# Gates and branch projections of a second block turned token-major: 8-core fused two-block kernel on Trainium2

## The chip, the cores and the metric

The kernel runs on all 8 cores of one Trainium2 chip. Each core makes the output of its own 128 of 1024 tokens, and every core reads all the weights. The time is the device time of the slowest core, in microseconds. Three runs took 493.60, 516.34 and 516.92 us, median 516.34; the profiled execution took 493.26 us.

## The reference

Two blocks follow each other on x of shape (1, 1024, 1024). The first (attention, a state-space branch, an MLP) is not touched. The second, in short:

```python
h = _rmsnorm(x, norm_g)
p = h @ w_in
(u, v, z_a, x_b, b_g, c_g, z_b, x_c, z_c, g_a, g_b, g_c) = jnp.split(p, ...)
y_a = (_gmlp_branch(u, v, ln_g, ln_b, w_s, b_s) * silu(z_a)) @ w_pa
y_b = (_shortconv_branch(x_b, b_g, c_g, conv_w, conv_b) * silu(z_b)) @ w_pb
y_c = (_pool_branch(x_c, w_pool, pool_scale) * silu(z_c)) @ w_pc
merged = sigmoid(g_a) * y_a + sigmoid(g_b) * y_b + sigmoid(g_c) * y_c
return _rmsnorm(x + merged @ w_o, final_g)
```

The three gates g_a, g_b, g_c are 1024 columns each of h @ w_in (1024 x 1024 weights each); w_pa, w_pb and w_pc are 512 x 1024, w_o is 1024 x 1024. All is float32.

## The kernel before

The program is written by hand for each engine, with semaphores between them. The weights come as "panels" of 128 partitions x 2048 f32 values (1 MB) in one array; a panel has 16 blocks of 128x128. `PANEL_RUNS` gives their order: for the second block cx, bx, v2, cz, bc, pw (the pool branch's weights, a quarter of a panel and the rest zeros), bb, bz, au, az, then ga, gb, gc (four panels each), cp, bp, ap (two each) and w3 (four, the output projection). They pass through a ring of six slots, `raw`. SyncE issues them in this order, each as soon as the panel six places before has been used: `panel(p)` (L461) waits for `tile_done` to reach the piece of work that last reads it. One load of the final gain as a broadcast row, `fin` (L528), stands in that queue ahead of the first gc panel.

`WORK` (L72 on) lists TensorE's pieces of work in order. Each has a PSUM bank (eight, taken in turn), `begin` waits for that bank's earlier eviction, and `end` counts up `tile_done`.

Most projections are *feature-major*: `wide` (L553, its matmul at L559) holds a 128x128 block of weights stationary and streams the 128 own tokens (or 144 with the halo of 16) past it. A panel is then 16 f32 matmuls of 128 columns. Three places work otherwise. `v2` (L826) is *token-major*: 128 tokens stationary, 512 weight columns streaming, f32. The first block's u and the output projection w3 are token-major in *three fp32r passes*: the f32 weights and the activations are both split in a high part (rounded to fp32r, a Copy on ScalarE) and a low part (value minus high part, a subtraction on VectorE), and high x high, high x low and low x high are added up, each as one fp32r matmul 512 columns wide.

For w3 the split panels are made in halves of 1024 columns: `w_high` (ScalarE, L1148) and `w_low` (VectorE, L1488) write `WH` and `WL`, which have four half slots each; `half_free` makes ScalarE wait until TensorE has used the half that lay there.

The order in the second block on TensorE: cx, mean square, bx, v2, cz, bc, pw, sg, bb, bz, au, az, ga, gb, gc, then the branch projections cp (input PY, pooled branch), bp (CV, short convolution), ap (UA, gated MLP), eight identity matmuls that put the residual x2 into the two output banks (L862), and w3 (L875, L876, L879). ScalarE evicts each gate tile with a sigmoid (L1120) into `GT`; VectorE multiplies each branch tile by its gate and sums into `M` (L1509 to L1516), feature-major, which is what w3 needs as its stationary operand; `MH` (ScalarE, L1160) and `ML` (VectorE, L1498) are its two parts. Behind w3 come a mean square on ScalarE, the root on GpSimd, the scaling on VectorE and the store.

Of the kernel before, what the change touches and what calls it, by code (L numbers as in the profile page):

```python
# [11 lines left out]
P = 128  # L12
CORES = 8
SEQ, D = 1024, 1024
# [51 lines left out]
SPLIT = [("w3", i) for i in range(4)]  # L66
# [95 lines left out]
for _n, _c in (("bb", 2), ("bz", 2), ("au", 2), ("az", 2), ("ga", 4), ("gb", 4), ("gc", 4)):  # L162
    for _i in range(_c):
        work((_n, _i), 1, (_n, _i))
for _n in ("cp", "bp", "ap"):
    for _i in range(4):
        work((_n, _i), 1, *(((_n, _i // 2),) if _i % 2 else ()))
# [35 lines left out]
def hybrid_kernel(nc, io, out):  # L203
# [4 lines left out]
    with ctx:  # L208
# [81 lines left out]
        GT = {n: then("G2" + n, [P, KD, OWN]) for n in "abc"}  # L290
        assert _place[0] <= 202, _place[0]
        fin = at("fin", [P, 2, W4], 118)
        M, MM = at("M", [P, KD, OWN], 72.5), at("MM", [P, 2, OWN], 90)
# [73 lines left out]
        vec_ready = {n: sem(f"{n}_vec") for n in "abc"}  # L367
        m2_ready, mh_ready, ml_ready = sem("m2_ready"), sem("m2_hi"), sem("m2_lo")
# [91 lines left out]
        def _(sp):  # L460
            def panel(p):  # L461
                if PREVIOUS[p] in (PANEL["u", 0], PANEL["u", 1]):
                    sp.wait_ge(wu_lo, KW * (PREVIOUS[p] + 1))
                elif PREVIOUS[p] is not None:
                    sp.wait_ge(tile_done, PANEL_END[PREVIOUS[p]])
                elif p >= FIRST:
                    filled(sp, ("u", TAU - 1))
                sp.dma_start(raw[:, SLOT[p], :], io["panels"][p]).then_inc(w_in[SLOT[p]], 16)
# [68 lines left out]
        def _(pe):  # L537
# [314 lines left out]
            for name, n in (("bb", 2), ("bz", 2), ("au", 2), ("az", 2), ("ga", 4), ("gb", 4), ("gc", 4)):  # L852
                project(name, n, False)
            for n, v in (("c", PY), ("b", CV), ("a", UA)):
                pe.wait_ge(vec_ready[n], 1)
                for i in range(4):
                    wide((n + "p", i), PANEL[n + "p", i // 2], 8 * (i % 2), KW, OWN, rows(v, 0, OWN))

            for n in range(2):
                begin(("w3", n))  # L860
                for k in range(4):
                    mm(psum(("w3", n))[:, k * P:(k + 1) * P], x2[:, 4 * n + k, HALO:N1], ident[:], start=(k == 0), stop=False,  # L862
                       skip_group_check=True)
            for n in range(2):
                dst = psum(("w3", n))
                for h in range(2):
                    p = PANEL["w3", 2 * n + h]
                    for j in range(2):
                        s = half_slot(p, j)
                        pe.wait_ge(w_lo, 2 * SPLIT_NO[p] + j + 1)  # L870
                        pe.wait_ge(mh_ready, 2 * h + j + 1)
                        hi, lo = (t[s][:].rearrange("p (b m) -> p b m", m=W4) for t in (WH, WL))
                        for k in range(2):
                            x = MH[:, 4 * h + 2 * j + k, :]
                            mm(dst, x, hi[:, k, :], start=False, stop=False, skip_group_check=True)  # L875
                            mm(dst, x, lo[:, k, :], start=False, stop=False, skip_group_check=True)  # L876
                        pe.wait_ge(ml_ready, 2 * h + j + 1)
                        for k in range(2):
                            last = mm(dst, ML[:, 4 * h + 2 * j + k, :], hi[:, k, :], start=False, stop=(h == 1 and j == 1 and k == 1),  # L879
                                      skip_group_check=True)  # L880
                        if j == 0:
                            last.then_inc(w_half, 1)
                    end(last, ("w3_part", n) if h == 0 else ("w3", n))

        @block.scalar
        def _(act):
# [236 lines left out]
            A(V2[:], psum(("v2", 0)), ACT.Gelu_apprx_tanh).then_inc(evicted[BANK["v2", 0]], 1)  # L1123
            for i in range(2):
                evict(("cz", i), CZ[:, 2 * i:2 * i + 2, :], ACT.Silu, OWN)
# [14 lines left out]
            for i in range(2):  # L1140
                evict(("au", i), UA[:, 2 * i:2 * i + 2, :], ACT.Gelu_apprx_tanh, OWN)
            for i in range(2):
                evict(("az", i), ZA[:, 2 * i:2 * i + 2, :], ACT.Silu, OWN)
            for n in "abc":
                for i in range(4):
                    evict(("g" + n, i), GT[n][:, 2 * i:2 * i + 2, :], ACT.Sigmoid, OWN)

# [6 lines left out]
            for n in range(2):  # L1154
                w_high(n, 0)
                w_high(n, 1)
            for i in range(4):
                sl = slice(2 * i, 2 * i + 2)
                act.wait_ge(m2_ready, i + 1)
                A(MH[:, sl, :], M[:, sl, :], ACT.Copy).then_inc(mh_ready, 1)  # L1160
            for n in range(2, 4):
                w_high(n, 0)
                w_high(n, 1)
# [5 lines left out]
        def _(dve):  # L1169
# [288 lines left out]

            all_freed(dve, "bx", 2)
# [23 lines left out]
            freed(dve, ("sg", 0))  # L1483
            all_freed(dve, "au", 2)
            link(TT(UA[:], UA[:], SG[:], ALU.mult))
            all_freed(dve, "az", 2)
            TT(UA[:], UA[:], ZA[:], ALU.mult).then_inc(vec_ready["a"], 1)
# [7 lines left out]
            def m_low(i):  # L1495
                sl = slice(2 * i, 2 * i + 2)
                dve.wait_ge(mh_ready, i + 1)
                TT(ML[:, sl, :], M[:, sl, :], MH[:, sl, :].bitcast(f32), ALU.subtract).then_inc(ml_ready, 1)  # L1498
            for n in "cba":
                if n == "a":  # L1500
                    for j in range(2):
                        w_low(0, j)
                        w_low(1, j)
                for i in range(4):
                    sl = slice(2 * i, 2 * i + 2)
                    filled(dve, (n + "p", i))
                    freed(dve, ("g" + n, i))
                    if n == "c":
                        TT(M[:, sl, :], tiles((n + "p", i), OWN), GT[n][:, sl, :], ALU.mult).then_inc(evicted[BANK[n + "p", i]], 1)  # L1509
                    else:  # L1510
                        TT(MM[:], tiles((n + "p", i), OWN), GT[n][:, sl, :], ALU.mult).then_inc(evicted[BANK[n + "p", i]], 1)
                        freed(dve, (n + "p", i))
                        if n == "b":
                            link(TT(M[:, sl, :], M[:, sl, :], MM[:], ALU.add))
                        else:
                            TT(M[:, sl, :], M[:, sl, :], MM[:], ALU.add).then_inc(m2_ready, 1)  # L1516
                            dve.wait_ge(m2_ready, i + 1)
                            if i:
                                m_low(i - 1)
            m_low(3)  # L1520
            for n in range(2, 4):
                w_low(n, 0)
                w_low(n, 1)
# [235 lines left out]
def panels(a):  # L1759
    w1, w2 = a["w_in"][0], a["w_in_2"][0]  # L1760
    q = w1[:, 0:512].reshape(D, KV, QG, HD).transpose(0, 2, 1, 3).reshape(D, 512)
    at = a["w_attn_branch"][0].reshape(KV, QG, HD, D).transpose(1, 0, 2, 3).reshape(512, D)
    pool = a["w_pool_2"][0].transpose(1, 0, 2).reshape(P, KW * P)
    pool = np.concatenate([pool, np.zeros((P, PAN - KW * P), np.float32)], axis=1)[None]

    def second(c, n=512):
        return blocks(w2[:, c:c + n])
    parts = {"u": whole_rows(w1[:, 768:1280]), "q": blocks(q), "kv": blocks(w1[:, 512:768]), "g": blocks(w1[:, 1280:]),
             "at": blocks(at), "gl": blocks(a["w_glu"][0]), "sb": blocks(a["w_ssm_branch"][0]), "wo": blocks(a["w_out"][0]),
             "fi": blocks(a["w_ff_in"][0]), "fo": blocks(a["w_ff_out"][0]), "v2": whole_rows(w2[:, A_V:A_V + 512]),  # L1770
             "cx": second(C_X), "cz": second(C_Z), "pw": pool, "bx": second(B_X), "bc": second(B_C), "bb": second(B_B),
             "bz": second(B_Z), "au": second(A_U), "az": second(A_Z), "ga": second(G_A, D), "gb": second(G_B, D),
             "gc": second(G_C, D), "cp": blocks(a["w_pc_2"][0]), "bp": blocks(a["w_pb_2"][0]), "ap": blocks(a["w_pa_2"][0]),
             "w3": np.concatenate([whole_rows(a["w_o_2"][0][:, n * W4:(n + 1) * W4]) for n in range(2)], axis=0)}
    return np.ascontiguousarray(np.concatenate([parts[name] for name, n in PANEL_RUNS], axis=0))
# [53 lines left out]
```

## Time and profile before

| | |
|---|---|
| median of the three runs | 516.34 us (493.60 to 516.92) |
| the profiled execution | 493.26 us |
| its span, slowest core | 491.6 us (cores 488.6 to 491.6) |
| TensorE busy | 465.9 us, 95% of the span |
| VectorE, ScalarE, GpSimd busy | 204.2, 136.1, 120.1 us |
| moved by DMA | 111.62 MB, mean 227 GB/s |

The span runs from the first to the last instruction of the slowest core. Busy times are sums over an engine's own instructions. PE is TensorE, PEld its weight loads, DVE VectorE, ACT ScalarE, POOL GpSimd, SP SyncE. An f32 matmul is recorded as two instructions, an fp32r matmul as one. All times below are of core 5 unless a row names another, in us from the start of the span.

### The profile page before, as it was taken

The page shows a single profiled execution, that of the slowest core. Times are in us where ns is not written, and L with a number is a line of the kernel's source. Part 1 is how long each engine was busy: PE and PEld are TensorE (multiplying, and loading weights), DVE is VectorE, ACT ScalarE, POOL GpSimd, SP SyncE. Part 2 cuts the span into 40 slices and gives each one's busy share as a digit, 9 for nine tenths or more (in the row PEclk, how much of TensorE's full clock was granted, in tenths as well). Part 3 has the DMA queues.
Part 4 walks back from the last instruction along what each step waited for, and adds up shares of the span by engine and source line. Part 5 has one row for each costly group of instructions (what it writes and reads, how often), then busy time and mean ns, then how long its engine had stood idle before and what let it go on. Part 6 is the DMA issues. An engine that isn't in the chain of part 4 may idle for free.

```text
span 491.6 us, 9955 instructions; the slowest of 8 cores (488.6 to 491.6 us)
## 1 busy us (share of the span) xinstructions
PE 465.9 (95%) x3686; PEld 440.3 (90%) x3686; DVE 204.2 (42%) x309; ACT 136.1 (28%) x272; POOL 120.1 (24%) x174
## 2 busy tenths in 40 slices
PE   0999999997999999999999999999999999999995
PEld 0778898996898999899999999998979999999994
DVE  3876997989995230622222000006254110000384
ACT  4846221785472413311111011102021023010322
POOL 2468998869980100100000000000000000000000
PEclk9999999999999899999999999999999999999999
DMA  7894138204389697367799887773697998998821
GB/s 211 279 311 179 37 129 301 85 3 172 99 85 317 202 365 252 114 230 279 262 253 336 305 283 267 267 259 115 229 291 258 335 307 293 275 353 306 299 95 44
DMA packets 24705, 111.62 MB, mean 227 GB/s; under 512 B 6507, under 2 KB 10452, under 8 KB 12500
## 3 DMA queue, kind: packets, MB, share of 16 engines
q1 hardware_dynamic: 23932, 110.34, 68.0%
q10 hardware_dynamic: 728, 0.65, 0.5%
q8 instruction: 32, 0.52, 0.5%
q14 instruction: 13, 0.11, 0.1%
HBM read 108.65 MB, written 1.15 MB: 223 GB/s over the span
## 4 chain that ended last, share of the span: by engine, by line
PE 81%; DVE 11%; DMA 2%; issue 2%; ACT 1%; DVEq 0%; SPq 0%; POOLq 0%; ACTq 0%
PE acc L559 47%; PE acc L806 13%; PE acc L619 3%; PE acc L622 3%; PE acc L625 3%; DMA raw<-in_panels 2%; PE acc L586 2%; PE acc L692 1%; PE acc L826 1%; PE acc L723 1%; DVE W L1340 1%; DVE tr L1339 1%; DVE W L1336 1%; PE acc L657 1%; DVE tr L1335 1%
## 5 line engine op out<-in xcount | busy, mean ns | idle before, releaser
L559 PEld LDWEIGHTS acc<-xh,raw 128*128 128x128 f32 x1280 | 149.7, 191 | 2.0 <-issue 2.0
L559 PE MATMUL acc<-xh,raw 128*128 128x128 f32 (+1 forms) x1280 | 150.6, 280 | 0.8 <-DVE xh L1412 0.8
L806 PE MATMUL acc<-HID,raw 128*128 128x144 f32 x512 | 63.2, 286 | 0.0
L806 PEld LDWEIGHTS acc<-HID,raw 128*128 128x128 f32 x512 | 62.9, 190 | 0.0
L559 PE MATMUL acc<-XN,raw 128*128 128x144 f32 x320 | 41.1, 289 | 0.5 <-DVE V L413 0.5
L559 PEld LDWEIGHTS acc<-XN,raw 128*128 128x128 f32 x320 | 40.1, 192 | 1.3 <-issue 1.3
L1183 DVE SCALAR_TENSOR_TENSOR MS<-acc,RM 128x144 f32<-128x144 f32 x2 | 0.6, 308 | 82.3 <-ACT RM L899 82.3
L619 PE MATMUL acc<-WUH,XPH 128*128 128x512 f32 x64 | 19.9, 432 | 11.6 <-ACT WUH L929 11.6
L1543 POOL TENSOR_TENSOR rstd<-rstd,half_neg 128x1 f32<-128x1 f32 x1 | 0.6, 563 | 119.9 <-DVE rstd L1525 119.9
L1543 POOL TENSOR_TENSOR lnr<-lnr,half_neg 128x1 f32<-128x1 f32 x1 | 0.6, 577 | 107.6 <-DVE lnr L1452 107.6
L619 PEld LDWEIGHTS acc<-WUH,XPH 128*128 128x128 f32 x64 | 12.5, 201 | 15.4 <-issue 13.1
L1085 ACT ACTIVATE SQ<-acc 128x288 f32<-128x288 f32 x8 | 3.3, 410 | 77.9 <-PE acc L806 58.8
L1424 DVE TENSOR_TENSOR R<-R,RH 128x288 f32<-128x288 f32 x16 | 7.3, 458 | 38.2 <-ACT R L1109 38.0
L1509 DVE TENSOR_TENSOR M<-acc,G2c 128x256 f32<-128x256 f32 x4 | 1.7, 425 | 47.7 <-PE acc L559 47.7
L1109 ACT ACTIVATE R<-acc 128x288 f32<-128x288 f32 x16 | 6.5, 409 | 51.5 <-PE acc L559 51.5
L622 PE MATMUL acc<-WUH,XPL 128*128 128x512 f32 x64 | 18.0, 404 | 0.0
L625 PE MATMUL acc<-WUL,XPH 128*128 128x512 f32 x64 | 18.0, 404 | 0.0
L559 PE MATMUL acc<-xg,raw 128*128 128x144 f32 x128 | 17.0, 289 | 1.0 <-DVE xg L1412 0.9
L559 PEld LDWEIGHTS acc<-xg,raw 128*128 128x128 f32 x128 | 16.0, 190 | 1.7 <-issue 1.7
L1201 DVE TENSOR_REDUCE sqs<-sq 128x128 f32<-128x1024 f32 x8 | 15.8, 1988 | 1.6 <-ACT sq L911 1.6
L559 PE MATMUL acc<-MG,raw 128*128 128x144 f32 x128 | 16.2, 286 | 0.0
L559 PEld LDWEIGHTS acc<-MG,raw 128*128 128x128 f32 x128 | 15.9, 190 | 0.0
(335 smaller groups left out, 736.3 us busy)
## 6 DMA issues: line engine op xcount, KB each, us to landing
raw<-in_panels SPq DMA_DIRECT2D x94, 1024.0 KB, 6.4
xp<-in_x_strided SPq DMA_DIRECT2D x8, 512.0 KB, 11.5
XN<-in_x_window SPq DMA_DIRECT2D x1, 1088.0 KB, 9.0
raw<-in_panels SPq DMA_DIRECT2D x2, 512.0 KB, 9.1
b_scr<-brow ACTq DMA_DIRECT2D x1, 612.0 KB
xres<-in_x_window SPq DMA_DIRECT2D x1, 576.0 KB, 7.0
wst<-in_w_s SPq DMA_DIRECT2D x1, 512.0 KB, 9.9
fin<-in_final_row SPq DMA_DIRECT2D x1, 512.0 KB, 9.4
```

The lines of the kernel that those rows point to most:

```text
L559: last = mm(tiles(key, n)[:, j, :], panel(p)[:, at_ + j * kb + k, :], x(k), start=(k == 0), stop=(k == kb - 1))
L586: last = mm(psum(key)[:, 0:n], ones[:], sq_[:, k, 0:n], start=(k == 0), stop=(k == KD - 1))
L619: mm(dst, XPH[:, t % 2, KW * h + k, :], halves(h, WUH)[:, k, :], start=(h == 0 and k == 0), stop=False)
L622: mm(dst, XPL[:, t % 2, KW * h + k, :], halves(h, WUH)[:, k, :], start=False, stop=False)
L625: last = mm(dst, XPH[:, t % 2, KW * h + k, :], halves(h, WUL)[:, k, :], start=False, stop=(h == 1 and k == KW - 1))
L657: last = mm(psum(("s", u), 2)[0:QT_ROWS, o:o + SPAN], QT[hp, j, n * QT_ROWS:(n + 1) * QT_ROWS], KT[hp, n * QT_ROWS:n * QT_ROWS + SPAN], st ...
L692: last = mm(psum(("vt", 0))[:, n * P:(n + 1) * P], XN[:, k, t0:t0 + P], panel(p)[:, KD + k, :], start=(k == 0), stop=(k == KD - 1))
L723: last = mm(psum(("v", i))[:, j * P:(j + 1) * P], ET[:, a, g2].rearrange("p r n -> p (r n)"), U[:, 2 * a + g2, :], start=True, stop=True)
L806: last = mm(tiles(("fo", i), N1)[:, j, :], panel(p)[:, k, :], HID[:, BLOCKS * h + k, :], start=(h == 0 and k == 0), stop=(h == 1 and k == ...
L1109: A(R[i % 2][:], tiles(("fi", i), N1), ACT.Relu).then_inc(evicted[BANK["fi", i]], 1)
L1201: nc.vector.reduce_sum(sqs[:, t % 2, :], sq[:, t % 2].rearrange("p k h -> p h k"), AX.X).then_inc(x_summed, 1)
L1424: link(TT(R[i % 2][:], R[i % 2][:], over_k(RH[:], 2, N1), ALU.mult))
```

## The change

- `SPLIT` now holds the twelve gate panels ahead of the four of w3, and all sixteen pass through `w_high` and `w_low`.
- The gates' weights are laid out as whole rows of 512 columns per k block. TensorE makes each gate in two tiles of 512 columns, token-major, in three fp32r passes, through a new `half_panel` that w3 uses too. For it the normalised input is split once, into `X2H` (ScalarE, after v2's eviction) and `X2L` (VectorE, after the layer norm).
- The branch projections are token-major too, in plain f32: two tiles of 512 columns each, four matmuls a tile.
- `GT` and `M` are token-major; products and sums are two operations of 512 columns where there were four of 256. `M` is then turned back by eight 128x128 transposes on TensorE (`merged_turned`), the first four ahead of the identity matmuls, the others behind them; `MH` and `ML` are made from PSUM.
- SyncE loads over a split panel once its low halves are made (`w_lo`), not once TensorE has used it.
- Of the pool panel only the 512 used columns are loaded.

```diff
-SPLIT = [("w3", i) for i in range(4)]
+SPLIT = [(name, i) for name in ("ga", "gb", "gc", "w3") for i in range(4)]
...
+                elif PREVIOUS[p] in SPLIT_NO:
+                    sp.wait_ge(w_lo, 2 * (SPLIT_NO[PREVIOUS[p]] + 1))
...
+                n = KW * P if p == PANEL["pw", 0] else PAN
+                sp.dma_start(raw[:, SLOT[p], 0:n], io["panels"][p][:, 0:n]).then_inc(w_in[SLOT[p]], 16)
...
+            def half_panel(dst, p, h, j, hi_of, lo_of, first, last_one, lo_wait=None):
+                s = half_slot(p, j)
+                pe.wait_ge(w_lo, 2 * SPLIT_NO[p] + j + 1)
+                hi, lo = (t[s][:].rearrange("p (b m) -> p b m", m=W4) for t in (WH, WL))
+                for k in range(2):
+                    x = hi_of[:, 4 * h + 2 * j + k, :]
+                    mm(dst, x, hi[:, k, :], start=first and k == 0, stop=False, skip_group_check=True)
+                    mm(dst, x, lo[:, k, :], start=False, stop=False, skip_group_check=True)
+                if lo_wait is not None:
+                    pe.wait_ge(lo_wait, 2 * h + j + 1)
+                for k in range(2):
+                    last = mm(dst, lo_of[:, 4 * h + 2 * j + k, :], hi[:, k, :], start=False, stop=last_one and k == 1,
+                              skip_group_check=True)
+                if j == 0:
+                    last.then_inc(w_half, 1)
+                return last
...
             for n, v in (("c", PY), ("b", CV), ("a", UA)):
                 pe.wait_ge(vec_ready[n], 1)
-                for i in range(4):
-                    wide((n + "p", i), PANEL[n + "p", i // 2], 8 * (i % 2), KW, OWN, rows(v, 0, OWN))
+                for m in range(2):
+                    p = PANEL[n + "p", m]
+                    begin((n + "p", m))
+                    panel_in(pe, p)
+                    for k in range(KW):
+                        last = mm(psum((n + "p", m)), v[:, k, :], panel(p, KW)[:, k, :], start=(k == 0), stop=(k == KW - 1))
+                    end(last, (n + "p", m))
+            def merged_turned(m):
+                begin(("mt", m))
+                pe.wait_ge(m2_ready, m + 1)
+                for k in range(4):
+                    f = slice((4 * m + k) * P, (4 * m + k + 1) * P)
+                    last = nc.tensor.transpose(psum(("mt", m))[:, k * P:(k + 1) * P], M[:, f], ident[:])
+                end(last, ("mt", m))
...
+            A(X2H[:], xh2[:, :, HALO:N1], ACT.Copy).then_inc(x2h_ready, 1)
...
+            for i in range(2):
+                evict(("au", i), UA[:, 2 * i:2 * i + 2, :], ACT.Gelu_apprx_tanh, OWN)
+                w_high(0, i)
+            for i in range(2):
+                evict(("az", i), ZA[:, 2 * i:2 * i + 2, :], ACT.Silu, OWN)
+                w_high(1, i)
+            for t in range(5):
+                w_high(2 * t + 2, 0)
+                w_high(2 * t + 2, 1)
+                w_high(2 * t + 3, 0)
+                gate_out(t)
+                w_high(2 * t + 3, 1)
+            gate_out(5)
...
+            TT(X2L[:], xh2[:, :, HALO:N1], X2H[:].bitcast(f32), ALU.subtract).then_inc(x2l_ready, 1)
...
+            link(TT(UA[:], UA[:], SG[:], ALU.mult))
+            w_low(0, 0)
+            w_low(0, 1)
+            all_freed(dve, "az", 2)
+            TT(UA[:], UA[:], ZA[:], ALU.mult).then_inc(vec_ready["a"], 1)
+            for n in range(1, 12):
+                w_low(n, 0)
+                w_low(n, 1)
...
+                        TT(M[:, half], M[:, half], MM[:], ALU.add).then_inc(m2_ready, 1)
+                        dve.wait_ge(m2_ready, m + 1)
+                        if m == 0:
+                            w_low(12, 0)
+                            w_low(12, 1)
```

## Rows read from the trace of the kernel before

**Rows 1.** The page, busy us (share of the span) and instructions:
```profile
PE 465.9 (95%) x3686; PEld 440.3 (90%) x3686; DVE 204.2 (42%) x309; ACT 136.1 (28%) x272; POOL 120.1 (24%) x174
```
**Rows 2.** The chain that ended last: start us, us, what:
```profile
380.00 93.10 PE acc L559 x832
473.11 1.79 PE acc L862 x16
...
485.90 0.60 ACT X3Q L1166
```
**Rows 3.** Waits from 340 to 492 us, one of ScalarE's: us in total, times, longest:
```profile
ACT G2b L1120 <- PE acc L559: 12.8, 4, 3.2
```
**Rows 4.** Stretches: length, busy us of each engine, PEclk, DMA share, GB/s:
```profile
375.00:380.00 5.00, 5.00 (x51) 4.71 (x49) 3.43 (x10) 1.19 (x4) 0.00 (x0) 1.00 0.64 216
...
420.00:425.00 5.00, 5.00 (x47) 5.00 (x46) 0.00 (x0) 0.38 (x1) 0.00 (x0) 1.00 1.02 215
425.00:430.00 5.00, 5.00 (x47) 5.00 (x47) 0.00 (x0) 0.38 (x1) 0.00 (x0) 1.00 0.99 346
...
408.85:451.40 42.55, 42.55 (x384) 42.55 (x383) 0.69 (x1) 5.89 (x13) 0.00 (x0) 1.00 0.92 307
...
472.80:485.80 13.00, 13.00 (x67) 10.76 (x66) 8.71 (x14) 6.15 (x10) 0.00 (x0) 1.00 0.01 1
```
**Rows 5.** Timeline: start us, us, engine, line, operation, idle before:
```profile
412.44 1.28 ACT L1120 ACT_TABLE_LOAD   x1 [3.17 <-PE acc L559]
...
423.18 0.38 ACT L1120 ACTIVATE G2a<-acc 128x256 f32<-128x256 f32 x1 [3.19 <-PE acc L559]
426.75 0.38 ACT L1120 ACTIVATE G2b<-acc 128x256 f32<-128x256 f32 x1 [3.19 <-PE acc L559]
...
451.39 7.23 PEld L559 LDWEIGHTS acc<-PY,raw 128*128 128x128 f32 x64
...
472.83 1.87 PEld L862 LDWEIGHTS acc<-ident,x 128*128 128x128 f32 x16
```
**Rows 6.** Timeline, the output projection's start and two half panels:
```profile
472.85 0.42 ACT L1160 ACTIVATE MH<-M 128x256 fp32r<-128x256 f32 x1 [6.52 <-DVE M L1516]
...
477.26 0.19 PEld L875 LDWEIGHTS acc<-WH,MH 128*128 128x128 f32 x1
...
478.62 0.19 PEld L875 LDWEIGHTS acc<-WH,MH 128*128 128x128 f32 x1
```
**Rows 7.** Timeline, the `v2` product and what follows it:
```profile
356.07 7.03 PE L826 MATMUL acc<-raw,xh 128*128 128x512 f32 x16
...
362.94 15.15 PE L559 MATMUL acc<-xh,raw 128*128 128x128 f32 x128
```
**Rows 8.** Timeline, 32 transposes of 128x128 in the first block:
```profile
88.22 3.53 PEld L700 LDWEIGHTS acc<-ident,UT 128*128 128x128 f32 x32
```
**Rows 9.** Timeline, VectorE ahead of the gates:
```profile
374.27 0.46 DVE L1463 TENSOR_TENSOR BX<-acc,BX 128x288 f32<-128x288 f32 x1 [4.82 <-PE acc L559]
...
381.77 0.69 DVE L1475 TENSOR_TENSOR PY<-PY,CZ 128x512 f32<-128x512 f32 x1 [0.38 <-DVE CV L1471]
```
**Rows 10.** The splitting of w3's panels, timeline and then by form (mean ns):
```profile
460.64 2.00 ACT L1153 ACTIVATE WH<-raw 128x1024 fp32r<-128x1024 f32 x2 [8.50 <-DMA raw<-in_panels]
...
467.26 4.63 DVE L1493 TENSOR_TENSOR WL<-raw,WH 128x1024 fp32r<-128x1024 f32 x4 [0.17 <-DVE M L1514]
...
L1493 DVE TENSOR_TENSOR WL<-raw,WH 128x1024 fp32r<-128x1024 f32 x8 | 9.3, 1220 | 0.7 <-ACT WH L1153 0.5 <-DVE M L1514 0.2
```
**Rows 11.** Stretch 425 to 445 us of core 4, then of core 5, columns as rows 4:
```profile
425.00:445.00 20.00, 20.00 (x181) 20.00 (x181) 0.00 (x0) 1.92 (x5) 0.00 (x0) 1.00 0.93 304
...
425.00:445.00 20.00, 20.00 (x181) 20.00 (x181) 0.00 (x0) 2.30 (x6) 0.00 (x0) 1.00 0.99 345
```
**Rows 12.** Panel loads from 380 to 470 us, and their issue on the timeline:
```profile
DMA to landing us min/median/max: 5.2/6.5/9.7
...
398.14 18.20 SPq L468 DMA_DIRECT2D raw<-in_panels  x6
```

More of the change, by code:

```diff
@@ L161 @@
 work(("sg", 0))
-for _n, _c in (("bb", 2), ("bz", 2), ("au", 2), ("az", 2), ("ga", 4), ("gb", 4), ("gc", 4)):
-    for _i in range(_c):
+for _n in ("bb", "bz", "au", "az"):
+    for _i in range(2):
         work((_n, _i), 1, (_n, _i))
+for _n in ("ga", "gb", "gc"):
+    for _i in range(2):
+        work((_n + "_part", _i), 0, (_n, 2 * _i))
+        work((_n, _i), 1, (_n, 2 * _i + 1))
 for _n in ("cp", "bp", "ap"):
-    for _i in range(4):
-        work((_n, _i), 1, *(((_n, _i // 2),) if _i % 2 else ()))
+    for _i in range(2):
+        work((_n, _i), 1, (_n, _i))
+for _i in range(2):
+    work(("mt", _i))
 for _i in range(2):
@@ L289, in hybrid_kernel @@
         PO, PY = then("PO", [P, KW, OWN]), then("PY", [P, KW, OWN])
-        GT = {n: then("G2" + n, [P, KD, OWN]) for n in "abc"}
-        assert _place[0] <= 202, _place[0]
+        GT = {n: then("G2" + n, [P, D]) for n in "abc"}
+        assert _place[0] <= 172, _place[0]
         fin = at("fin", [P, 2, W4], 118)
-        M, MM = at("M", [P, KD, OWN], 72.5), at("MM", [P, 2, OWN], 90)
+        M, MM = at("M", [P, D], 72.5), at("MM", [P, W4], 90)
+        X2H, X2L = at("X2H", [P, KD, OWN], 48, f32r), at("X2L", [P, KD, OWN], 52, f32r)
         MH, ML = at("MH", [P, KD, OWN], 76.5, f32r), at("ML", [P, KD, OWN], 80.5, f32r)
@@ L851, in _ @@
             end(last, ("sg", 0))
-            for name, n in (("bb", 2), ("bz", 2), ("au", 2), ("az", 2), ("ga", 4), ("gb", 4), ("gc", 4)):
-                project(name, n, False)
+            for name in ("bb", "bz", "au", "az"):
+                project(name, 2, False)
+            def half_panel(dst, p, h, j, hi_of, lo_of, first, last_one, lo_wait=None):
[14 more added lines that the diff above has]
+                return last
@@ new lines, in _ @@
+            pe.wait_ge(x2h_ready, 1)
+            pe.wait_ge(x2l_ready, 1)
+            for name in ("ga", "gb", "gc"):
+                for n in range(2):
+                    begin((name, n))
+                    for h in range(2):
+                        for j in range(2):
+                            last = half_panel(psum((name, n)), PANEL[name, 2 * n + h], h, j, X2H, X2L, h == 0 and j == 0,
+                                              h == 1 and j == 1)
+                        end(last, (name + "_part", n) if h == 0 else (name, n))
@@ L863, in _ @@
                        skip_group_check=True)
+            merged_turned(1)
             for n in range(2):
@@ L868, in _ @@
                     for j in range(2):
-                        s = half_slot(p, j)
-                        pe.wait_ge(w_lo, 2 * SPLIT_NO[p] + j + 1)
                         pe.wait_ge(mh_ready, 2 * h + j + 1)
[L872 to L882, printed above, removed]
+                        last = half_panel(dst, p, h, j, MH, ML, False, h == 1 and j == 1, ml_ready)
                     end(last, ("w3_part", n) if h == 0 else ("w3", n))
@@ L1139, in _ @@
                 evict(("bz", i), BZ[:, 2 * i:2 * i + 2, :], ACT.Silu, OWN)
[L1140 to L1146, printed above, removed]
             def w_high(n, j):
@@ L1153, in w_high, with gate_out @@
                 A(WH[half_slot(p, j)][:], raw[:, SLOT[p], j * HALF:(j + 1) * HALF], ACT.Copy).then_inc(w_hi, 1)
-            for n in range(2):
+            for i in range(2):
[4 more added lines that the diff above has]
+                w_high(1, i)
+            def gate_out(t):
+                name, m = "g" + "abc"[t // 2], t % 2
+                filled(act, (name, m))
+                A(GT["abc"[t // 2]][:, m * W4:(m + 1) * W4], psum((name, m)), ACT.Sigmoid).then_inc(evicted[BANK[name, m]], 1)
+            for t in range(5):
[5 more added lines that the diff above has]
+            gate_out(5)
+            for n in range(12, 14):
                 w_high(n, 0)
                 w_high(n, 1)
[L1157 to L1161, printed above, removed]
+            for m in range(2):
+                filled(act, ("mt", m))
+                for j in range(2):
+                    i = 2 * m + j
+                    A(MH[:, 2 * i:2 * i + 2, :], psum(("mt", m))[:, 2 * j * P:2 * (j + 1) * P].rearrange("p (k t) -> p k t", k=2),
+                      ACT.Copy).then_inc(mh_ready, 1)
+            for n in range(14, 16):
                 w_high(n, 0)
@@ L1482, in _ @@
             TT(CV[:], CV[:], BZ[:], ALU.mult).then_inc(vec_ready["b"], 1)
[L1483 to L1487, printed above, removed]
             def w_low(n, j):
@@ L1520, in _ @@
-            m_low(3)
-            for n in range(2, 4):
+            freed(dve, ("sg", 0))
+            all_freed(dve, "au", 2)
+            link(TT(UA[:], UA[:], SG[:], ALU.mult))
[6 more added lines that the diff above has]
+                w_low(n, 1)
+            for n in "cba":
+                for m in range(2):
+                    half = slice(m * W4, (m + 1) * W4)
+                    filled(dve, (n + "p", m))
+                    freed(dve, ("g" + n, m))
+                    if n == "c":
+                        TT(M[:, half], psum((n + "p", m)), GT[n][:, half], ALU.mult).then_inc(evicted[BANK[n + "p", m]], 1)
+                        freed(dve, (n + "p", m))
+                        continue
+                    TT(MM[:], psum((n + "p", m)), GT[n][:, half], ALU.mult).then_inc(evicted[BANK[n + "p", m]], 1)
+                    freed(dve, (n + "p", m))
+                    if n == "b":
+                        link(TT(M[:, half], M[:, half], MM[:], ALU.add))
+                    else:
+                        TT(M[:, half], M[:, half], MM[:], ALU.add).then_inc(m2_ready, 1)
[3 more added lines that the diff above has]
+                            w_low(12, 1)
@@ L1522, in _ @@
+            w_low(13, 0)
+            for m in range(2):
+                dve.wait_ge(mh_ready, 2 * m + 2)
+                for j in range(2):
+                    i = 2 * m + j
+                    TT(ML[:, 2 * i:2 * i + 2, :], psum(("mt", m))[:, 2 * j * P:2 * (j + 1) * P].rearrange("p (k t) -> p k t", k=2),
+                             MH[:, 2 * i:2 * i + 2, :].bitcast(f32), ALU.subtract).then_inc(ml_ready, 1)
+            w_low(13, 1)
+            for n in range(14, 16):
                 w_low(n, 0)
@@ L1764, in panels, with halves @@
     pool = np.concatenate([pool, np.zeros((P, PAN - KW * P), np.float32)], axis=1)[None]
+    def halves(w):
+        return np.concatenate([whole_rows(w[:, n * W4:(n + 1) * W4]) for n in range(2)], axis=0)
     def second(c, n=512):
@@ L1771, in panels @@
              "cx": second(C_X), "cz": second(C_Z), "pw": pool, "bx": second(B_X), "bc": second(B_C), "bb": second(B_B),
-             "bz": second(B_Z), "au": second(A_U), "az": second(A_Z), "ga": second(G_A, D), "gb": second(G_B, D),
-             "gc": second(G_C, D), "cp": blocks(a["w_pc_2"][0]), "bp": blocks(a["w_pb_2"][0]), "ap": blocks(a["w_pa_2"][0]),
+             "bz": second(B_Z), "au": second(A_U), "az": second(A_Z), "ga": halves(w2[:, G_A:G_A + D]),
+             "gb": halves(w2[:, G_B:G_B + D]), "gc": halves(w2[:, G_C:G_C + D]), "cp": halves(a["w_pc_2"][0]),
+             "bp": halves(a["w_pb_2"][0]), "ap": halves(a["w_pa_2"][0]),
              "w3": np.concatenate([whole_rows(a["w_o_2"][0][:, n * W4:(n + 1) * W4]) for n in range(2)], axis=0)}
```

27 lines of the change are left out of this document (4 added, 23 removed).

## Prediction

> **What bounds the kernel now.** I read the shares first: TensorE is busy 95% of the span, VectorE 42%, ScalarE 28% [rows 1]. The chain that ended last says where: from 380.00 us on it is one unbroken run of 832 f32 matmul records for 93.1 us, then the identity matmuls, then the fp32r passes, and behind the last of them only the mean square, the root and the scaling, from 485.90 on [rows 2]. The list of waits names ScalarE and VectorE waiting for TensorE, and TensorE for nobody [rows 3]. So until the last matmul the order of TensorE is the time, and each column it no longer streams is a gain unless its weights come late. Here the second thing to see is the DMA: in the gates' stretch the engines' share is 0.92, and from 425 to 430 us it is 0.99 with TensorE busy all of the 5 us [rows 4]. The change speeds the consumer up just there.
>
> **Gates.** Now 12 panels, each 16 matmuls, each recorded twice (one record per half of the f32 value): 384 records between the start at 408.85 and the first record of the pooled branch at 451.39 [rows 4, 5], 42.5 us; by the distance of two sigmoid evictions it is 3.57 us a panel [rows 5], so 42.9 us. I take 42.7. After: 24 half panels of 6 fp32r matmuls, 512 wide. The output projection does exactly this today: a half panel starts every 1.36 us (477.26 to 478.62) [rows 6]. 24 times 1.36 is 32.7 us. **Minus 10.0 us.**
>
> **Branches.** The title speaks of three passes for them; the diff leaves operands and panels plain f32, only the shape turns: 24 matmuls 512 wide for 96 matmuls 128 wide. Now they are 451.39 to 472.83, 21.4 us [rows 5]. The `v2` product has the new form: 8 matmuls, 16 records, from 356.07 to 362.94, 6.87 us [rows 7]; three times that is 20.6 us. **Minus 0.8 us.**
>
> **Turning the merged sum.** Eight transposes are new. 32 of this form take 3.53 us of weight loads in the first block [rows 8], 0.11 us each, so 0.9 us, all on TensorE's path, since nothing beside it can start earlier. Are they waited for? Let T be the end of the last branch matmul. The sum's first half is added from T-3.4 (product and addition 0.69 each, as the 512-wide one in [rows 9]) to T-2.0; then VectorE makes two low halves at 1.16 us each (four in 4.63) [rows 10], until T+0.4 (0.1 of signal with it); product and addition of the second half end at T+1.9. TensorE meanwhile turns the first half (0.44) and runs the eight identity matmuls (1.8 us) [rows 2]: it comes to the second turn at T+2.2, 0.3 us after its operand. ScalarE's high parts (0.42 each [rows 6]) are hidden; the first low part stands behind another 1.16 us of VectorE and is ready at T+3.8, TensorE wants it at T+3.6: 0.2 us. **Plus 1.1 us.** If that 0.3 us of cover is gone, the difference appears one for one.
>
> **Splitting the gates' weights** adds 24 operations of 1.00 us to ScalarE (two in 2.00) and 24 of 1.16 us to VectorE [rows 10]. Beside 32.7 us of matmuls that is 24 us plus six 512-wide sigmoids of 0.6 us (as the one such operation in [rows 2]) on ScalarE, and 27.8 us on VectorE, idle here today (0.69 us busy) [rows 4]. Cover: four half slots, so a slot freed by TensorE must be refilled in three half panels, 4.1 us; ScalarE, VectorE and a signal need 2.4. Only at the start is it tight: the first sigmoid comes with its 1.28 us table load [rows 5] ahead of the eighth half, which is then ready some 0.2 us late. **Plus 0.2 us.** The split of x2 (128x1024 too: 1.0 us on ScalarE, 1.2 on VectorE) falls behind the layer norm; queued behind it on VectorE are the `bc` products, before which it waits 4.8 us for TensorE now [rows 9]: nothing, and 1.2 us on them, not on TensorE, if that cover is gone. For a Copy between two Gelu evictions the rows show no table load either way; it is bounded by 0 and 2.6 us (two loads) on a ScalarE that is idle 3.2 us before each eviction, so I take 0.
>
> **Weights arriving.** One panel is 1.049 MB; at 2.72 us each the gates ask for 385 GB/s. What the trace gives when saturated: cores 4 and 5, a pair, got 304 and 345 GB/s at shares of 0.93 and 0.99 [rows 11]; that is 649 together, some 325 a core, 3.2 us a panel. Core 5 alone at 345 would be 3.04; core 4's 304 is 3.45. Panels land 6.5 us after issue [rows 12]. Issues stand at 398.14, then every 3.57 (six in 18.2 us) [rows 12], the third of them the fifth gate panel: issued 405.3, landed 411.8. From there back to back: the next seven panels at 3.2, and the final gain, which is between them; it costs 1.9 us for the 0.65 MB that 420 to 425 us moved less than 425 to 430, and 1.5 for its own 0.52 MB [rows 4], 3.4 us. The twelfth gate panel lands at 411.8+22.4+3.4 = 437.6. TensorE wants its first half at 408.85 + 22×1.36 = 438.8, less the 2.4 us of splitting: 436.4. **Plus 1.2 us**; the bounds by the same sum are 0 (3.04 us a panel, landing 436.3) and 3.1 (3.45, landing 439.5). Slots are free in time, since splitting now releases them, not TensorE: 2 to 3 us earlier each. The queue's order is unchanged, and the final gain sits one release earlier in time. Behind the gates the branches take one panel per 3.43 us, which 3.2 sustains.
>
> The Trainium skill (HBM Reference, Specifications) gives about 358 GB/s a core when both cores of a pair stream. By that rule a panel is an estimated 2.93 us, the weights are never late, and the sum would be 1.2 us lower. The saturated rows do not reach it: 649 GB/s for the pair.
>
> **The pool panel** drops 0.79 MB around 375 us, where the share was 0.64 and TensorE busy throughout [rows 4]: 0, and up to 0.5 us of earlier backlog, inside the range.
>
> **The sum.** -10.0 - 0.8 + 1.1 + 0.2 + 1.2 = -8.3 us. The profiled execution took 493.26 us (span 491.6, 1.7 around it), so **485.0 us**. That stands beside the lowest of the three runs, 493.60; the median of the three, 516.34, is 23 us above both, and nothing in this profile has its price, so range and chances are on the profiled execution's scale. No change is distinguished within about 2%, 9.9 us: 483.4 to 503.1.
>
> **Rivals.**
> 1. *The DMA never bites.* For: core 5 drew 345 GB/s beside its pair. Against: with core 5 at 0.99 the pair stood at 649. -9.5 us, 483.8; with a start of the ring that costs nothing and 42.9 for the old gates, 483.3. Chance 0.22. The 358 GB/s of the Trainium skill (HBM Reference, Specifications) would put the time here.
> 2. *The weights pace all of the gates.* Every core reads faster at the same time, and the slowest core sets the time. At 3.45 us a panel the stall is 3.1, 486.9; at 3.57, the pace at which the present gates take panels and so the least that the DMA sustained, the last one lands at 440.3 (3.9 late) and the branches lose six times 0.14: 488.5. For: share 1.00 and the slowest core's 304. Chance 0.25.
> 3. *The half slots become the bound, and it is slower than before.* One mechanism: VectorE's low half must be done before TensorE may touch the half panel. Its price is 24 times what it exceeds 1.36 us. It decides at 1.75 us a half: then the gates take 42 us and the gain is gone; at 2.0 us they take 48 and the time is about 498. Against: the longest mean in the trace is 1.22 us, while the DMA ran [rows 10]. For: never was it made 24 times in a row beside a saturated DMA. Chance 0.06.
> 4. *It does not do what it says.* If the fp32r pitch did not hold beside loading panels (the 13 us of [rows 6] had a DMA share of 0.01 [rows 4]), half panels of 1.6 us would leave -2.5 us: 491. Chance 0.05.
>
> The forecast itself (484 to 486.5) has 0.42. **Range 481.5 to 490.5**: below, rival 1 with a gain of 1.5 us for the pool panel and the earlier frees; above, rival 2 to its end; rivals 3 and 4 lie mostly outside. Faster by over 2% needs under 483.4: half of rival 1 and some tenths of the forecast's low side, 0.28. Slower by over 2% is the far part of rival 3, 0.03. Within 2%: 0.69.
>
> **What would show it.** A half panel every 1.36 us from the start of the gates, and PE waiting (for VectorE's low parts, these for ScalarE, these for the raw panel's DMA) only at the last three or four gate panels, 1 to 2 us in all, with DMA share 1.00: step right. No such wait: rival 1. Waits at every panel from the sixth on: rival 2. Low halves above 1.36 us each, ScalarE waiting for no DMA: rival 3. Branch stretch of 20.6 us; about 14 us from its end to the last matmul, 13.0 now [rows 5, 4]. The forecast is wrong if the gates' stretch comes out under 32 or over 37 us, or if TensorE waits at the second turn.

## The result

The changed kernel is a little faster, and measurably so. Three executions took 486.92, 487.26 and 488.06 us, those of the kernel before 492.0 and 493.6; their ratio is 0.9891, 95% interval 0.9843 to 0.9938. Repeated (485.73, 486.67 and 491.39 us) beside ten executions of before (mean 493.40), it was 0.9892 (0.9827 to 0.9956). That is 5.4 us. The profiled execution took 486.92 us with a span of 484.9; 485.0 had been forecast, 1.9 us too low. (A die of the chip at times runs at a granted clock of some 0.93 instead of 0.99, and takes some 4 to 5% longer; all times and all mean spans here leave such executions and such cores out.)

The page after, busy us (share of the span) and instructions, against [rows 1]:

```profile
PE 458.1 (94%) x3310; PEld 413.3 (85%) x3310; DVE 231.6 (48%) x324; ACT 159.4 (33%) x291; POOL 119.5 (25%) x174
```

TensorE's sum fell by 7.8 us, VectorE's rose by 27.4 and ScalarE's by 23.3: the 24 low and high halves, as costed. TensorE still bounds, but no longer alone: the chain below passes through ScalarE and VectorE too.

The chain that ended last, core 4 (start us, us, what), against [rows 2]. Ahead of the branches it now passes through other engines:

```profile
417.97 1.06 ACT WH L1191
419.12 1.24 DVE WL L1548
420.50 0.47 PE acc L873
...
444.05 20.60 PE acc L900 x48
464.65 0.44 PE acc L909 x4
465.09 1.79 PE acc L916 x16
466.96 0.64 PE acc L909 x4
467.68 0.39 ACT MH L1217
468.13 0.43 DVE ML L1584
468.69 0.70 PE acc L878 x2
...
479.02 0.60 ACT X3Q L1224
```

One reads here: the branches (L900) are 20.60 us, as forecast. From the end of the branches to the final square (L1166 before, L1224 now) it is 479.02 - 464.65 = 14.37 us, where [rows 2] give 485.90 - 473.11 = 12.79: **+1.6 us**, forecast +1.1. And TensorE waits for VectorE, VectorE for ScalarE, within the gates (420.50, 419.12) and at the first low part of the merged sum (468.13 to 468.69).

The gates are the rest. By core, from their first matmul record to the branches' first (us), in the first profile of the changed kernel (e1 to e4 expect by another mark, some 0.4 us shorter):

| core | 0 | 1 | 2 | 3 | 4 | 5 | 6 | 7 | mean |
|---|---|---|---|---|---|---|---|---|---|
| gates | 35.7 | 33.4 | 35.0 | 34.2 | 33.6 | 33.4 | 33.6 | 34.8 | 34.2 |

Before, they were 42.9 us (12 panels of some 3.57 us, [rows 5]). Cores now differ by 2.3 us. On core 0, the latest, the waits between 407 and 444 us were (us in total, times, longest):

```profile
ACT WH L1191 <- DMA raw<-in_panels: 4.8, 4, 1.7
PE acc L873 <- DVE WL L1548: 1.3, 3, 0.6
```

The first of the four ends at 428.49 us, so they stand at the last four gate panels:

```profile
428.49 2.01 ACT L1191 ACTIVATE WH<-raw 128x1024 fp32r<-128x1024 f32 x2 [1.72 <-DMA raw<-in_panels]
```

Core 1, the other of its pair, has no wait for a panel at all and one of 0.3 us for VectorE. Cores 0 and 1 in the stretch 418 to 438 us (columns as in [rows 4]), and in the five microseconds of it in which they differ most:

```profile
418.00:438.00 20.00, 18.86 (x80) 14.66 (x81) 15.83 (x14) 14.14 (x16) 0.00 (x0) 1.00 0.93 312
420.00:425.00 5.00, 5.00 (x24) 4.14 (x23) 4.85 (x5) 4.42 (x5) 0.00 (x0) 1.00 0.69 234
...
418.00:438.00 20.00, 20.00 (x90) 16.57 (x89) 17.76 (x16) 15.96 (x18) 0.00 (x0) 1.00 1.00 348
420.00:425.00 5.00, 5.00 (x24) 4.14 (x23) 4.81 (x5) 4.19 (x6) 0.00 (x0) 1.00 0.99 388
```

One core got 312 GB/s, the other 348; over the 20 us that is 0.7 MB. Between 420 and 425 us alone core 0 moved 0.8 MB less; its final gain's load, issued at 412.19, landed 12.6 us later, and its DMA engines were busy for 0.69 of those five microseconds only. That the other core of the pair took the bandwidth away is not shown. In two other pairs both cores got the same 304 and 305 GB/s, with gates of 35.0 and 34.2 us in one and 33.6 and 34.8 in the other; and core 4, at 352, was no earlier than core 5 at 308 (33.6 and 33.4).

The time of a program on eight cores is that of its slowest, and that is not always the core with the latest weights. In this profile it is core 4 (span 484.9 us): its gates take 33.6 us, but start at 410.3, those of core 0 (484.5 us) at 407.9. The cores start their gates between 406.6 and 410.3 us; why they differ so early stays open.

### The profile page after: what moved, and what is told of

It reads as the page before. It is cut to its first block, busy times and chain, and to the rows that moved or that the text cites. A ratio compares the mean times of both kernels' runs of the same rounds, so it can differ in the third digit from the quotient of the medians.

```text
span 484.9 us, 9283 instructions; the slowest of 8 cores (481.3 to 484.9 us)
## 1 busy us (share of the span) xinstructions
PE 458.1 (94%) x3310; PEld 413.3 (85%) x3310; DVE 231.6 (48%) x324; ACT 159.4 (33%) x291; POOL 119.5 (25%) x174
## 4 chain that ended last, share of the span: by engine, by line
PE 80%; DVE 12%; issue 3%; DMA 3%; ACT 2%; DVEq 0%; SPq 0%; POOLq 0%; ACTq 0%
PE acc L570 34%; PE acc L817 13%; PE acc L900 4%; PE acc L630 3%; PE acc L636 3%; PE acc L633 3%; PE acc L878 3%; PE acc L873 3%; PE acc L874 3%; DMA raw<-in_panels 3%; PE acc L597 2%; PE acc L703 2%; PE acc L837 1%; PE acc L734 1%; DVE W L1398 1%
## 5 line engine op out<-in xcount | busy, mean ns | idle before, releaser
L570 PE MATMUL acc<-xh,raw 128*128 128x144 f32 (+1 forms) x896 | 107.8, 282 | 0.8 <-DVE xh L1470 0.8
L570 PEld LDWEIGHTS acc<-xh,raw 128*128 128x128 f32 x896 | 106.8, 191 | 2.0 <-issue 2.0
L570 PE MATMUL acc<-XN,raw 128*128 128x144 f32 x320 | 40.9, 288 | 0.4 <-DVE V L421 0.4
L1548 DVE TENSOR_TENSOR WL<-raw,WH 128x1024 fp32r<-128x1024 f32 x32 | 38.0, 1223 | 5.9 <-ACT WH L1191 4.8
L1191 ACT ACTIVATE WH<-raw 128x1024 fp32r<-128x1024 f32 x32 | 33.0, 1055 | 22.7 <-DMA raw<-in_panels 19.4
L630 PE MATMUL acc<-WUH,XPH 128*128 128x512 f32 x64 | 20.1, 429 | 11.1 <-ACT WUH L972 10.9
L873 PE MATMUL acc<-WH,X2H 128*128 128x512 f32 x48 | 19.0, 397 | 0.3 <-DVE WL L1548 0.3
L874 PE MATMUL acc<-WL,X2H 128*128 128x512 f32 x48 | 18.7, 390 | 0.0
## 6 DMA issues: line engine op xcount, KB each, us to landing
fin<-in_final_row SPq DMA_DIRECT2D x1, 512.0 KB, 12.2
```

What stands on the lines that cost most here:

```text
L570: last = mm(tiles(key, n)[:, j, :], panel(p)[:, at_ + j * kb + k, :], x(k), start=(k == 0), stop=(k == kb - 1))
L630: mm(dst, XPH[:, t % 2, KW * h + k, :], halves(h, WUH)[:, k, :], start=(h == 0 and k == 0), stop=False)
L873: mm(dst, x, hi[:, k, :], start=first and k == 0, stop=False, skip_group_check=True)
L1191: A(WH[half_slot(p, j)][:], raw[:, SLOT[p], j * HALF:(j + 1) * HALF], ACT.Copy).then_inc(w_hi, 1)
L1548: TT(WL[s][:], raw[:, SLOT[p], j * HALF:(j + 1) * HALF], WH[s][:].bitcast(f32), ALU.subtract).then_inc(w_lo, 1)
```

## The experiments

Theory A: the gates' stretch lacks DMA, chiefly for the final gain's load that stands in it; the less served core of a pair pays, and so the slowest core more than the mean. Its main rival B: the splitting chain on ScalarE and VectorE is late of itself, alike on all cores. The mean span over cores stands beside the time, since it rests on more values; for the kernel before it is 490.1 us, measured twice.

| kernel | gates by core, least / mean / most | mean core span (cores) | mean time |
|---|---|---|---|
| before | 42.9 | 490.1 (116) | 493.40 |
| changed, first profile | 33.4 / 34.2 / 35.7 | 482.8 (28) | 487.4 |
| e1 changed again | 33.4 / 34.4 / 35.6 | 482.5 (42) | 487.9 |
| e2 gain last | 33.4 / 33.4 / 33.5 | 481.6 (38) | 485.08 |
| e3 half loads | 33.4 / 33.4 / 33.5 | 481.6 (50) | 484.36 (one) |
| e4 gates in f32 | 41.2 / 41.2 / 41.3 | 489.5 (76) | 493.11 |
| e5 gain last, orders | 32.7 / 32.8 / 32.8 | 480.3 (36) | 484.46 (one) |
| e6 longer low half | 45.6 / 45.6 / 45.7 | 493.9 (18) | none |
| e7 whole pool panel | 33.4 / 33.9 / 34.7 | 482.1 (26) | none |
| e8 gain from 128 rows | 33.4 / 33.7 / 34.6 | 481.9 (26) | none |

### e1, the changed kernel again

No edit.

> The changed kernel once more, as the yardstick of this call. In the first profile the gates took 33.0 to 35.3 us by core, 0.3 to 2.6 over 24 half panels of 1.36 us. Theory A (a pair of cores shares what HBM gives, one of them is served later, and the slowest core sets the time): again one or two cores above 34.5 us and others near 33.0, not the same ones. Rival B (a fixed cost of the splitting chain): all cores alike. Ratio to before about 0.989.

Core 0 to 7: 35.2, 35.1, 33.9, 35.6, 33.4, 34.3, 34.6, 33.4 us. The late cores are 0, 1, 3 and 6 now, four where one or two were expected, and core 0 again; core 7 went from 34.8 to 33.4. Most of it is no fixed cost of the chain, against B. But cores 0 and 1, a pair, are late together at 307 and 308 GB/s in 418 to 438 us, so that one core of a pair is served later is not borne out.

### e2, the final gain's load behind the last panel

```diff
-            for p in range(PANEL["fo", 0], PANEL["gc", 0]):
+            for p in range(PANEL["fo", 0], NPAN):
                 panel(p)
             sp.wait_ge(NORM["mlp"]["x"], 2)
             sp.dma_start(fin[:]...)
-            for p in range(PANEL["gc", 0], NPAN):
-                panel(p)
```

> The final gain's load moved from ahead of the first gc panel to behind the last panel; nothing else. Theory A: the 3.4 us of DMA that it took are gone from the gates' stretch, so no core waits for a panel there: gates 33.0 to 33.6 us on all cores, the slowest core 1.5 to 2.5 us earlier than the changed kernel, ratio to before 0.984 to 0.986. Rival B (ScalarE and VectorE are late of themselves): gates as before, 33 to 35.3. Rival C (the load is late at the end instead): the scaling waits for it, slower by up to 3 us.

Ratio to before 0.9834 (0.9818 to 0.9849), executions 484.74 to 485.32 us; all eight cores at 33.4 or 33.5 us. No wait for a panel is left in the gates on any of the eight cores; what core 0 still waits for in the gates is this:

```profile
PE acc L871 <- DVE WL L1546: 0.3, 1, 0.3
```

In 418 to 438 us cores 0 and 1 now moved:

```profile
418.00:438.00 20.00, 19.68 (x88) 16.00 (x87) 18.20 (x16) 17.19 (x20) 0.00 (x0) 1.00 1.00 339
418.00:438.00 20.00, 20.00 (x90) 16.57 (x89) 15.94 (x14) 14.40 (x16) 0.00 (x0) 1.00 1.00 346
```

339 and 346 GB/s, 685 for the pair, the highest pair here (the others 666 to 672). With the load in its old place the pairs stood at 609 to 660 in the first profile and at 615 to 632 in e1. So one load of 0.5 MB in the queue cost the core with the latest gates 2.2 us and the mean core 0.9 to 1.2 (482.5 or 482.8 to 481.6). The time fell by 2.3 to 2.9 us, and the slowest of the four executions (485.32) is under the fastest of the changed kernel's six (485.73). Rival C is out: from the branches' first matmul to the end of the span core 0 takes 40.8 us, 40.9 before the move.

### e3, half of each gate panel loaded

```diff
+                if PANEL["ga", 0] <= p < PANEL["cp", 0]:
+                    n = HALF
```

> Of each gate panel only the first half is loaded, the second half of the slot keeps what lay there; all instructions of the engines stay. Theory A: with 6.3 MB less to fetch ScalarE never waits for a panel in the gates; all cores 33.0 us, the rest of the stall (some 0.3 us at the first sigmoid's table load) stays. The time falls by 2 to 3 us against the changed kernel. Rival B: no core changes.

The gain's load is in its old place here, and two cores came to the gates some 18 us after the others. Gates 33.4 or 33.5 us on all cores, as in e2, with 6.3 MB less to bring in; the two agree in the mean core too, 481.6. So e2 had already taken away all that the DMA costs there, and 33.4 us is the floor of the instructions and their order. B is right about 0.7 us (33.4 against 32.7) and about nothing more.

### e4, gates token-major in plain f32

```diff
-                        for j in range(2):
-                            last = half_panel(...)
+                        p = PANEL[name, 2 * n + h]
+                        panel_in(pe, p)
+                        for k in range(KW):
+                            last = mm(psum((name, n)), xh2[:, KW * h + k, HALO:N1], panel(p, KW)[:, k, :], ...)
```

(with `w_high`, `w_low`, `X2H` and `X2L` for the gates left out)

> The gates token-major in plain f32, four matmuls of 512 columns a panel, no splitting; branches, turn and w3 as in the changed kernel. By the v2 product (0.859 us a matmul) the gates take 48 times 0.859 = 41.2 us with no wait for a panel (3.44 us a panel is slower than the DMA). Against the changed kernel 41.2 minus 33.0 to 35.3: 6 to 8 us slower, ratio to before 1.000 to 1.004. If instead the three passes were worth only what they measured in the total (5.4 us), it would be 0.5 us slower than before.

Ratio 0.9994 (0.9982 to 1.0006), a little under the 1.000 to 1.004 expected. Core 3 on the timeline (start us, us, engine, line):

```profile
409.48 41.37 PE L890 MATMUL acc<-raw,xh 128*128 128x512 f32 x96
450.68 1.88 PE L900 MATMUL acc<-raw,PY 128*128 128x512 f32 x4
```

96 records, 41.2 us to the next work: 0.429 a record, just what [rows 7] gave. Turning everything token-major in f32 thus gains nothing in all: the gates save 1.7 us, the branches 0.8, the turn of the merged sum gives 1.6 back, and of the remaining 0.9 the mean core shows 0.6, the time 0.3. Against e2 the mean core is 7.9 us longer, and the gates are 41.2 - 33.4 = 7.8 us longer: the three passes are the whole gain.

### e5, three orders changed on e2's base

```diff
-            for i in range(2):
-                evict(("az", i), ...)
-                w_high(1, i)
+            evict(("az", 0), ...)
+            w_high(1, 0)
+            w_high(1, 1)
+            evict(("az", 1), ...)
+            table_of(ACT.Sigmoid)
...
+                if n == "a":
+                    w_low(12, 0)
...
                         if m == 0:
-                            w_low(12, 0)
                             w_low(12, 1)
-            w_low(13, 0)
             for m in range(2):
+                if m == 1:
+                    w_low(13, 0)
```

(and VectorE's product of UA with ZA behind the low halves of the fourth gate panel)

> Three orders changed, no work: the final gain's load last (as e2); at the tail VectorE makes one low half ahead of the last branch's first product and the low parts of the merged sum ahead of the next low half; at the start the sigmoid's table is loaded before the first gate is done, the second gate panel's high half is made before the last Silu, and the product with ZA waits until six low halves are made. Theory A (what is left above 24 times 1.36 = 32.7 us are orders on ScalarE and VectorE): gates 32.7 to 32.9 instead of 33.4 us on every core, tail 13.5 instead of 14.0, time 1.0 to 1.2 us under e2, about 484.0. Rival B (the pitch beside loading panels is 1.39): gates stay at 33.3.

Gates 32.8 us on all cores (24 times 1.36 is 32.7) and from the first transpose to the last matmul's start 13.3 us instead of 14.0. The mean core is 480.3 us, 1.3 under e2, and its one execution took 484.46, where 484.0 was expected. Rival B falls: beside loading panels the pitch is that of [rows 6]. Which of the orders gives the 0.6 us at the start is not separated. The start of the tail on the timeline of core 0:

```profile
461.39 0.69 DVE L1577 TENSOR_TENSOR M<-M,MM 128x512 f32<-128x512 f32 x1
462.25 0.76 DVE L1587 TENSOR_TENSOR ML<-acc,MH 128x256 fp32r<-128x256 f32 x2 [0.17 <-DVE M L1577]
...
462.83 0.47 PE L871 MATMUL acc<-WH,MH 128*128 128x512 f32 x1
...
463.84 0.62 PE L876 MATMUL acc<-WH,ML 128*128 128x512 f32 x2
```

The first two low parts (L1587) are done at 463.01, just behind TensorE's start on w3 (462.83), and its matmuls on them (463.84) start without a wait. There is no ratio to before for this version; by the mean core it is 9.8 us under before, the best here.

### e6, VectorE's low half made longer, on e2's base

```diff
+                if 0 < n < 12:
+                    link(TT(MM[:], raw[:, SLOT[p], j * HALF:j * HALF + W4], WH[s][:, 0:W4].bitcast(f32), ALU.subtract))
                 TT(WL[s][:], ...)
```

> On e2's base: from the second gate panel on VectorE does, ahead of each low half, one more subtraction of 512 columns (0.7 us, into an unused buffer), so 1.16 becomes 1.9 us a half. This is rival 3 of the prediction, made real. If its price is right, a half panel then starts every 1.9 us and the gates take 33.4 + 22 times 0.5 to 0.55 = 44 to 46 us, the time is 496 to 498, slower than before. If the ring of four half slots hid more than one period, less.

Core 0, gates, VectorE by line (xcount | busy us, mean ns | idle before), and two of TensorE's last matmul pairs of a half panel on the timeline:

```profile
L1548 DVE TENSOR_TENSOR WL<-raw,WH 128x1024 fp32r<-128x1024 f32 x22 | 27.0, 1225 | 2.3
L1547 DVE TENSOR_TENSOR MM<-raw,WH 128x512 f32<-128x512 f32 x22 | 15.1, 685 | 0.0
...
427.48 0.62 PE L876 MATMUL acc<-WH,X2L 128*128 128x512 f32 x2
429.41 0.62 PE L876 MATMUL acc<-WH,X2L 128*128 128x512 f32 x2
```

VectorE has no gap before the added operation, and TensorE starts a half panel every 1.93 us. Gates 45.6 us on all cores; 22 times (1.93 - 1.36) is 12.5, measured 12.2 over e2. The four half slots hide nothing of a slower producer. The mean core is 493.9 us, 3.8 slower than before; I had said 496 to 498 for the time, which was not had, but by the 3.3 us between mean core and time of the kernel before (493.40 against 490.1) is an estimated 497. Rival 3 was a true mechanism with a true price; its condition was not met, since a low half takes 1.16 us.

### e7, the whole pool panel loaded again

```diff
-                n = KW * P if p == PANEL["pw", 0] else PAN
+                n = PAN
```

> The changed kernel with the whole pool panel loaded again (0.79 MB more). Prediction: 0, at most 0.5 us. Theory A (the ring absorbs it some 30 us ahead of the gates): gates by core 33.4 to 35.7 as in the changed kernel, ratio to before 0.989. Rival B (the backlog reaches the gates): the slowest core's gates 36 us or more.

Gates 33.4 to 34.7 us, mean 33.9, not above the changed kernel's; mean core 482.1, where the changed kernel had 482.5 and 482.8. The smaller load is worth nothing that shows here. But four cores came to the gates at some 432 us, when the others (from 405 to 409) were nearly through, and there is no time to compare, so a few tenths stay open.

### e8, the final gain's place filled from 128 different rows

```diff
-            sp.dma_start(fin[:]..., bass.AP(io["final_row"].tensor, 0, [[0, P], [1, D]]))
+            sp.dma_start(fin[:]..., io["panels"][0][:, 0:D])
```

> The changed kernel with the final gain read at its old place in the queue as 128 different rows of 4 KB of a weight panel instead of one row of 4 KB 128 times (the output is scaled by other values). Same bytes into the core. I put the broadcast at 3.4 us of DMA, 1.9 of them for its slow source. If so, the slowest core's gates fall from 35.2 to 35.7 us to about 33.8 and the landing from 12 us to about 7. If it costs by its bytes alone, nothing changes.

Gates 33.4 to 34.6, mean 33.7, which leans towards "the one source row is what costs"; but four cores of this profile came to the gates at 432 to 433 us, the others at 406 to 409, so they did not load side by side as in e1. And the load landed in 10.9 us against 12.3 in e1, not 7; around it the rate still falls, on core 0 to 238 and 229 GB/s in 416 to 418 and 418 to 420 us. Inconclusive. What share of its 2.2 us is the row, what the bytes and what the shorter rows (4 KB each, a panel's are 8) stays open.

## Why the prediction was right or wrong

**Its sign and its terms were mostly right; what it called "within 2%" was not "no change".** The sum said -8.3 us, 1.7%, and I put 0.69 on "same" because I took 2% as what a measurement of this kernel tells from nothing. The step that failed first is that bound: the interval of the measured ratio is 0.5% wide to each side, so 1.1% is clearly a gain. A forecast of 1.7% should have been called faster.

**The size was too large by 2.9 us** (8.3 against 5.4). Term by term:

- *Gates, -10.0.* From 42.9 to 33.4 us where no panel is late (e2, e3): -9.5. The pitch was right to 0.01 us (e5: 32.8). I had said 42.7 and 32.7.
- *Start of the ring, +0.2.* It is 0.7 (33.4 against 32.7), 0.5 too little. The place was right, the first sigmoid's table load ahead of the eighth half; the chain behind it is longer than I had it. TensorE, at 1.36 us a half from 410.3 on, wants the eighth half at 419.8 and starts it at 420.5. Up to there ScalarE loads the table (416.18), does the sigmoid and then the high half (417.97), VectorE idles for 1.61 us and then makes the low half (419.12). On the timeline of core 4:

```profile
411.75 5.76 DVE L1548 TENSOR_TENSOR WL<-raw,WH 128x1024 fp32r<-128x1024 f32 x5
...
416.18 1.28 ACT L1202 ACT_TABLE_LOAD   x1 [0.28 <-PE acc L878]
417.48 0.60 ACT L1202 ACTIVATE G2a<-acc 128x512 f32<-128x512 f32 x1
...
419.12 9.55 DVE L1548 TENSOR_TENSOR WL<-raw,WH 128x1024 fp32r<-128x1024 f32 x8 [1.61 <-ACT WH L1191]
...
420.47 0.19 PEld L873 LDWEIGHTS acc<-WH,X2H 128*128 128x128 f32 x1 [0.71 <-issue]
```

- *Weights arriving, +1.2.* This is the step that was mis-sized. The sign that I had named held: waits at the last four gate panels only. The mean core paid 0.8 and 1.0 us (34.2 and 34.4 against 33.4), about what the sum gave; the latest core paid 2.3 (35.7) and 2.2 (35.6), and the time 2.3 to 2.9 (487.4 and 487.9 against e2's 485.08). I took a pair's rate divided by two, and so a mean, for a time that is the slowest core's. The final gain's load, which I priced at 3.4 us of DMA, is the cause: with it behind the panels nothing is late. How it comes to cost one core more than another was only argued, by the sharing within a pair, and the rates above speak against that.
- *Branches, -0.8.* Right: 20.60 us.
- *Turning the merged sum, +1.1.* It is 1.6. The cover of the second turn held, by little (the second four transposes start at 466.96, behind identity matmuls that ended at 466.88, the sum ready at 466.81). The wait for the first low part of the sum was 0.4 and not 0.2, and the other 0.3 us lie in short gaps where one kind of work follows another, which were not in the sum.
- *The split of x2, the pool panel, a Copy between two Gelu evictions: 0.* Right as far as e7 shows. The timeline has no table load between the two Gelu evictions (401.21 and 403.51).

With the measured terms (the start of the ring is within the -9.5) the mean core gives -9.5 + 0.9 - 0.8 + 1.6 = -7.8, measured -7.5. Without late weights the same terms give -8.7, and e2's greatest span, averaged over its executions, is 8.6 under before's (483.2 against 491.8). The changed kernel's is 485.5 and 486.0, 5.7 to 6.3 under. With the 2.3 of the latest core the sum gives -6.4; that fits, though the latest core and the slowest are not always one, as core 4 shows, so the last part rests on three executions each. The time itself has another 0.3 us: between the greatest span and the time lie 1.9 us now and 1.6 before. What makes that difference stays open.

**The rivals.** Rival 1 (no weights late) is e2: 485.08, where it had 483.3 to 483.8, by the same two terms too low. Rival 2 came out in its size in part (2.3 us late, where it had 3.1 and more), but not in its sign: it had waits at every panel from the sixth on, and core 0 waits at the last four. Rival 3 is e6. Rival 4 (a slower pitch beside loading panels) fell in e5. The range, 481.5 to 490.5, held the time.

The 358 GB/s a core of the Trainium skill (HBM Reference, Specifications) was not reached in 418 to 438 us of the first profile: six cores had 304 to 312 GB/s, the best two 348 and 352. The highest pair, e2's 685 GB/s, is 343 a core: by that page a panel is an estimated 2.93 us, by the row 3.06.

## What to carry to other kernels

When a change speeds up the consumer of streamed weights, lay out what stands in the load queue during that stretch: one load of 0.5 MB in the wrong place cost the core with the latest gates 2.2 us, and moving it cost nothing. On a program over many cores, price late weights for the core on which they come latest, not for the mean. And where several engines hand work on with little to spare, one-time costs (a table load, a product that nobody waits for yet) belong ahead of the chain or behind it: with those orders changed, e5 lost 0.6 of the 0.7 us.

## What was not expected of the hardware

Two cores of a pair that ask for the same did not always get the same over 20 us: 312 and 348 GB/s here, 304 and 345 in [rows 11]; other pairs got the same within 1 GB/s. A broadcast load of 0.5 MB took 9.3 us to land in the kernel before, where a panel of 1 MB took 6.5 (core 5, medians). On the changed kernel's page it is 12.2 against 6.7 (DMA issues: count, KB each, median us to landing), but that 6.7 is over the whole program: in 407 to 440 us, with more loads in the queue, a panel took 12.8 on the same core.

```profile
raw<-in_panels SPq DMA_DIRECT2D x93, 1024.0 KB, 6.7
fin<-in_final_row SPq DMA_DIRECT2D x1, 512.0 KB, 12.2
```
